# Stick breaking turned round: two sigmoids and a scan along the keys, queries on partitions

**Profiler page.** The page is one execution under the profiler, slowest core; times in us unless marked ns, Lnnn a source line. Parts: engine busy times, 40 slices in busy tenths (PEclk is TensorE's granted clock), DMA queues, the critical chain, the costliest instruction groups (busy, mean ns, idle before and its releaser), DMA issues. The chain is left out here.

```text
span 1105.7 us, 15200 instructions; the slowest of 8 cores (1087.9 to 1105.7 us)
## 1 busy us (share of the span) xinstructions
PE 1005.2 (91%) x6136; PEld 846.1 (77%) x6136; DVE 594.9 (54%) x959; ACT 453.2 (41%) x782; POOL 104.1 (9%) x128
## 2 busy tenths in 40 slices
PE   1779999999999999998999994799999999976977
PEld 1779999999999999998888894687655444435755
DVE  5556556666666655542563204657765666554521
ACT  3423433434333333332435211157766666662220
POOL 0000000000000000000000002123222222211000
PEclk9899999999999999999889996999999999996989
DMA  3522322232222332232224717936321150005110
GB/s 109 181 77 97 124 80 82 96 101 102 84 97 78 124 104 97 96 106 96 87 91 139 190 59 256 227 85 180 97 76 29 29 102 1 1 13 90 45 49 39
DMA packets 60453, 105.38 MB, mean 95 GB/s; under 512 B 9632, under 2 KB 45344, under 8 KB 57824
## 3 DMA queue, kind: packets, MB, share of 16 engines
q1 hardware_dynamic: 60384, 104.42, 31.2%
HBM read 69.73 MB, written 29.16 MB: 89 GB/s over the span
## 5 line engine op out<-in xcount | busy, mean ns | idle before, releaser
L347 PE MATMUL a_chan_ps<-a_h_hi,a_wc_hi 128*128 128x256 f32 x640 | 186.3, 291 | 11.1 <-DVE a_h_lo L141 8.5
L348 PE MATMUL a_chan_ps<-a_h_lo,a_wc_hi 128*128 128x256 f32 x640 | 182.0, 284 | 0.0
L349 PE MATMUL a_chan_ps<-a_h_hi,a_wc_lo 128*128 128x256 f32 x640 | 181.8, 284 | 0.0
L361 PE MATMUL a_tok_ps<-a_wt_hi,a_h_hi 128*128 128x264 f32 (+1 forms) x512 | 160.1, 313 | 7.4 <-DVE a_wt_lo L383 7.3
L362 PE MATMUL a_tok_ps<-a_wt_lo,a_h_hi 128*128 128x264 f32 (+1 forms) x512 | 159.2, 311 | 0.0
L363 PE MATMUL a_tok_ps<-a_wt_hi,a_h_lo 128*128 128x264 f32 (+1 forms) x512 | 159.1, 311 | 0.0
L347 PEld LDWEIGHTS a_chan_ps<-a_h_hi,a_wc_hi 128*128 128x128 f32 x640 | 123.7, 193 | 12.5 <-DVE a_h_lo L141 9.2
L348 PEld LDWEIGHTS a_chan_ps<-a_h_lo,a_wc_hi 128*128 128x128 f32 x640 | 123.8, 193 | 0.4
L349 PEld LDWEIGHTS a_chan_ps<-a_h_hi,a_wc_lo 128*128 128x128 f32 x640 | 123.6, 193 | 0.0
L361 PEld LDWEIGHTS a_tok_ps<-a_wt_hi,a_h_hi 128*128 128x128 f32 x512 | 97.1, 190 | 8.1 <-DVE a_wt_lo L383 7.8
L1129 DVE SCALAR_TENSOR_TENSOR s_e<-s_e,s_z_ps 128x512 f32<-128x512 f32 (+1 forms) x88 | 56.2, 639 | 79.0 <-ACT s_e L991 78.1
(11 more groups left out here) (254 smaller groups left out, 1816.2 us busy)
## 6 DMA issues: line engine op xcount, KB each, us to landing
a_xt<-in_x_view SPq DMA_DIRECT2D x16, 1024.0 KB, 4.9
tok<-a_tok SPq DMA_DIRECT2D x16, 652.0 KB, 3.0
b_w_raw<-in_w_own SPq DMA_DIRECT2D x20, 512.0 KB, 3.5
i_k_space<-ks SPq DMA_DIRECT2D x32, 256.0 KB, 4.3
km<-a_km_tok SPq DMA_DIRECT2D x16, 384.0 KB, 2.7
r_v<-tok SPq DMA_DIRECT2D x3, 1552.0 KB, 15.7
r_km<-km SPq DMA_DIRECT2D x3, 1536.0 KB, 9.6
ks<-a_ks_hi SPq DMA_DIRECT2D x16, 256.0 KB, 2.6
```

The lines of the kernel that those rows point to most:

```text
L347: nc.tensor.matmul(out, wc_hi[:, i, k, :], hi[:, k, :], start=(k == 0), stop=False)
L348: nc.tensor.matmul(out, wc_hi[:, i, k, :], lo[:, k, :], start=False, stop=False)
L349: mm = nc.tensor.matmul(out, wc_lo[:, i, k, :], hi[:, k, :], start=False, stop=(k == KC - 1))
L361: nc.tensor.matmul(out, hi[:, k, t], wt_hi[half][:, k, :], start=(k == 0), stop=False)
```

**Old kernel.**

| what | value |
|---|---|
| timed runs, median of 3 | 1113.49 us (1112.57 to 1113.6) |
| profiled execution, slowest core (core 3) | span 1105.7 us; its page gives no other time of it |
| the 8 cores' spans | 1087.9 to 1105.7 us |
| TensorE busy | 1005.2 us, 91% |
| VectorE busy | 594.9 us, 54% |
| ScalarE busy | 453.2 us, 41% |
| GpSimd busy | 104.1 us, 9% |

**Reference program.**

```python
z = einsum('bhqd,bhkd->bhqk', q_blk, kf) * d ** -0.5
before = key_pos[None, :] < q_pos[:, None]
u = where(before, log_sigmoid(-z), 0.0)
rem = cumsum(u, axis=3, reverse=True) - u
a = where(before, exp(log_sigmoid(z) + rem), 0.0)
out = einsum('bhqk,bhkd->bhqd', a, vf)
```

**Patch.** Queries go on partitions and keys along the row. A unit is one own query tile, one pair of heads and a block of 512 keys: 40 units, 1024 columns each, from the newest block to the oldest. TensorE computes z in plain f32 (no high and low parts, so that keys and queries are no longer split and keys are stored once); ScalarE takes sigmoid(z) and sigmoid(-z); VectorE multiplies up the second backwards along the keys with one scan per head, starting from the value the later block left; GpSimd multiplies the first by the scan's result, shifted by one key; TensorE transposes the weights, ScalarE copies them back, and TensorE multiplies by the values. Units on the diagonal (8 of 40) mask both sigmoids first. The keys and values come in blocks of 512 keys with a ring of three.

```diff
+KEY_BLOCK, KEY_RING = 512, 3
+KEY_BLOCKS, BTILES = SEQ // KEY_BLOCK, KEY_BLOCK // P
+PAIRS = SB_HEADS // 2
...
-                    sp.wait_ge(ks_split, (g + 1) * KS_BLOCKS)
-                    for part, src in enumerate((ks_hi, ks_lo)):
-                        sp.dma_start(A["ks"][part].rearrange("(b p) t -> p b t", p=P)[:, :, at], src[g % 2][:].bitcast(F32)).then_inc(ks_out[g % 2], 16)
+                    sp.wait_ge(ks_kept, (g + 1) * KS_BLOCKS)
+                    sp.dma_start(A["ks"].rearrange("(b p) t -> p b t", p=P)[:, :, at], ks[g % 2][:]).then_inc(ks_out[g % 2], 16)
...
-                    for b in range(KS_BLOCKS):
-                        n = g * KS_BLOCKS + b
-                        dve.wait_ge(ks_hi_done, n + 1)
-                        nc.vector.tensor_tensor(ks_lo[g % 2][:, b, :], chan_ps[:, (g * CHAN_BLOCKS + KM_BLOCKS + b) % 3, 0:GROUP],
-                                                ks_hi[g % 2][:, b, :].bitcast(F32), ALU.subtract).then_inc(ks_split, 1)
...
-                sp.wait_ge(qs_lo_done, 2)
-                inputs.load_queries(sp)
...
-                        nc.scalar.activation(qs_hi[:, m, :], src, ACT.Copy, scale=HEAD ** -0.5).then_inc(kept, 1)
+                        nc.scalar.activation(own["qs"][:, m, :], src, ACT.Copy, scale=HEAD ** -0.5).then_inc(kept, 1)
...
+    def load_block(self, queue, i):
+        tile, b = (KEY_BLOCKS - 1 - i) * BTILES, i % KEY_RING
+        src = self.A["ks"].rearrange("(m p) t -> p m t", p=P)[:, :, tile * P:(tile + BTILES) * P]
+        queue.dma_start(self.keys[b], src).then_inc(self.kv_in[b], 16)
+        queue.dma_start(self.values[b], self.A["tok"][:, tile:tile + BTILES, VS_AT:]).then_inc(self.kv_in[b], 16)
...
+    units = [(i, j, m) for i in range(KEY_BLOCKS) for j in range(OWN) if 2 * j + 1 >= KEY_BLOCKS - 1 - i for m in range(PAIRS)]
...
+    first_of_block = {units_through(i - 1): i for i in range(KEY_BLOCKS)}
+    newest = lambda n: 2 * units[n][1] + 1 == KEY_BLOCKS - 1 - units[n][0]
+    N = KEY_BLOCK
+    ZR, BR, RR, TR, WR, AR = 2, 3, 2, 2, 2, 2
...
+        beta = [sb(f"beta{b}", [P, 2, N]) for b in range(BR)]
+        rest = [sb(f"rest{b}", [P, 2, N]) for b in range(RR)]
+        left = [sb(f"left{b}", [P, 2, N + 2]) for b in range(TR)]
...
+                k = 0
+                for i in range(KEY_RING, KEY_BLOCKS):
+                    sp.wait_ge(z_done, units_through(i - KEY_RING))
+                    sp.wait_ge(av_done, units_through(i - KEY_RING))
+                    inputs.load_block(sp, i)
+                    while k < min(KC, 2 * (i - KEY_RING + 1)):
+                        sp.dma_start(w_out[:, k, :], A["w_out"][:, k, :]).then_inc(w_out_in, 16)
+                        k += 1
                 heads.load_heads(sp)
                 heads.load_rows(sp, 0)
             @block.scalar
             def _(act):
...
+                act.preload_act_table_set("sigmoid_and_others")
+                act.wait_ge(zero_set, 1)
+                nc.scalar.activation(inputs.warm[:], zero[:], ACT.Copy).then_inc(warm_set, 1)
+                def take(n):
+                    if n < UNITS:
+                        z = n % ZR * 2
                         act.wait_ge(z_done, n + 1)
...
+                        if n >= BR:
+                            act.wait_ge(weighed, n - BR + 1)
+                        nc.scalar.activation(beta[n % BR][:], z_ps[:, z:z + 2, :], ACT.Sigmoid).then_inc(beta_done, 1)
+                        if n >= RR:
+                            act.wait_ge(scanned, 2 * (n - RR + 1))
+                        nc.scalar.activation(rest[n % RR][:], z_ps[:, z:z + 2, :], ACT.Sigmoid, scale=-1.0).then_inc(rest_done, 1)
+                def keep_turned(n):
+                    act.wait_ge(turn_done, n + 1)
+                    if n >= AR:
+                        act.wait_ge(av_done, n - AR + 1)
+                    nc.scalar.activation(turned[n % AR][:], t_ps[:], ACT.Copy).then_inc(turned_kept, 1)
+                take(0)
+                take(1)
+                for s in range(UNITS):
+                    take(s + 2)
+                    keep_turned(s)
             @block.tensor
             def _(pe):
...
+                pe.wait_ge(zero_set, 1)
+                for m in range(PAIRS):
+                    nc.tensor.matmul(o_ps[:, m, :], zero[:, 0:P], zero[:], start=True, stop=True)
                 def z(n):
                     if n < UNITS:
...
+                        i, j, m = units[n]
+                        if n in first_of_block:
+                            pe.wait_ge(kv_in[i % KEY_RING], 32 * (i // KEY_RING + 1))
+                        if n >= ZR:
+                            pe.wait_ge(rest_done, n - ZR + 1)
+                        for h in range(2):
...
+                            at = slice(h * HEAD, (h + 1) * HEAD)
+                            mm = nc.tensor.matmul(z_ps[:, n % ZR * 2 + h, :], qs[at, m, j * P:(j + 1) * P], keys[i % KEY_RING][at, m, :], start=True, stop=True)
                         mm.then_inc(z_done, 1)
+                def turn(n):
+                    pe.wait_ge(weighed, n + 1)
+                    if n:
+                        pe.wait_ge(turned_kept, n)
+                    else:
+                        pe.wait_ge(const_in, 48)
+                    for h in range(2):
+                        for c in range(BTILES):
+                            mm = nc.tensor.transpose(t_ps[:, h, c, :], weight[n % WR][:, h, c * P:(c + 1) * P], ident[:])
+                    mm.then_inc(turn_done, 1)
                 def output(n):
...
+                    i, j, m = units[n]
+                    pe.wait_ge(turned_kept, n + 1)
+                    for c in range(BTILES):
+                        for h in range(2):
+                            at = (2 * m + h) * HEAD
+                            mm = nc.tensor.matmul(o_ps[h * HEAD:(h + 1) * HEAD, m, j * P:(j + 1) * P], values[i % KEY_RING][:, c, at:at + HEAD],
+                                                  turned[n % AR][:, h, c, :], start=False, stop=True, skip_group_check=True)
+                    mm.then_inc(av_done, 1)
                 z(0)
                 z(1)
                 for s in range(UNITS):
                     z(s + 2)
...
+                    turn(s)
+                    if s:
+                        output(s - 1)
                 output(UNITS - 1)
             @block.gpsimd
             def _(pool):
+                nc.gpsimd.memset(zero[:], 0.0).then_inc(zero_set, 1)
                 for n in range(UNITS):
...
+                    pool.wait_ge(scanned, 2 * (n + 1))
+                    if n >= WR:
+                        pool.wait_ge(turn_done, n - WR + 1)
+                    nc.gpsimd.tensor_tensor(weight[n % WR][:], beta[n % BR][:], left[n % TR][:, :, 1:N + 1], ALU.mult).then_inc(weighed, 1)
             @block.vector
             def _(dve):
...
+                dve.wait_ge(const_in, 48)
+                def prepare(n):
                     if n < UNITS:
...
+                        i, j, m = units[n]
+                        if newest(n):
+                            dve.wait_ge(beta_done, n + 1)
+                            at = beta[n % BR][:, :, N - P:]
+                            nc.vector.tensor_tensor(at, at, before[:].unsqueeze(1).to_broadcast([P, 2, P]), ALU.mult).then_inc(masked, 1)
+                            dve.wait_ge(rest_done, n + 1)
+                            at = rest[n % RR][:, :, N - P:]
+                            nc.vector.tensor_tensor(at, at, inputs.after[:].unsqueeze(1).to_broadcast([P, 2, P]), ALU.max).then_inc(masked, 1)
+                        if n >= TR:
+                            dve.wait_ge(weighed, n - TR + 1)
+                        last = left[n % TR][:, :, N:N + 1]
+                        if newest(n):
+                            nc.vector.memset(last, 1.0).then_inc(last_set, 1)
+                        else:
+                            dve.wait_ge(carry_done, carried[n])
+                            nc.vector.tensor_copy(last, carry[:, j * PAIRS + m, :].unsqueeze(2)).then_inc(last_set, 1)
+                carried = {n: units.index((units[n][0] - 1, *units[n][1:])) + 1 for n in range(UNITS) if not newest(n)}
+                masked_by = {n: 2 * (at + 1) for at, n in enumerate(n for n in range(UNITS) if newest(n))}
+                prepare(0)
+                for n in range(UNITS):
+                    i, j, m = units[n]
+                    dve.wait_ge(rest_done, n + 1)
+                    dve.wait_ge(last_set, n + 1)
+                    if newest(n):
+                        dve.wait_ge(masked, masked_by[n])
+                    t = left[n % TR]
+                    for h in range(2):
+                        nc.vector.tensor_tensor_scan(t[:, h, 0:N][:, ::-1], rest[n % RR][:, h, ::-1], zero[:], t[:, h, N:N + 1], ALU.mult, ALU.add).then_inc(scanned, 1)
+                    prepare(n + 1)
+                    dve.wait_ge(scanned, 2 * (n + 1))
```

(60 more changed lines are left out.)

248 lines of the change are left out of this document (35 added, 213 removed).

**Effect.**

| | time, median (range) | ratio to before, 95% interval |
|---|---|---|
| before, on the same chip | 1113.03 us (1110.88 to 1113.6) | |
| after | **1046.92 us** (1041.23 to 1047.08) | 0.94 [0.9373, 0.9426] |

What follows compares the result with a forecast made beforehand. TensorE bound the old stage; VectorE scans and GpSimd product in turn would bound the new: 40 x 5.09 us plus head, masks and tail, 220.2 against 264.2 (-44), and -1 for edits: 1113.5 to 1068 us, range 1045 to 1095.

Steps and rivals of the forecast that it cites:

- The decider: New stage: VectorE's scans and GpSimd's product, each reading two SBUF inputs, do not run side by side; 5.09 us a unit.
- ScalarE's cover: New stage: ScalarE's 3.15 us a unit lies beside the scans and product and was costed at nothing.
- T: Period of one unit in the new stage: scans, copy, product and handovers in sequence, 5.09 us, bounds 4.5 to 5.75.
- two scans: VectorE, per unit: two scans of 512 columns at 1.25 us each, 2.5 us.
- copy, handovers: Per unit: 0.15 us for the VectorE copy that goes first and 0.1 for two handovers.
- the lower bound that I gave: Least unit period forecast for the new stage: 4.5 us, from 2.45 + 1.98 + 0.1.
- Head, masks, tail: Stage time outside the 40 periods: 6.5 us before the first scan, 6.7 for diagonal masks, 3.4 after the last product.
- rival 1: New stage: scan and product overlap after all; 1024 us, or 997 with z at 1.0 and few shape changes; chance 0.17.
- about where it was: ScalarE in the new stage: as many columns as the old Exp, Ln, Exp, 126 us in all.
- The edits costed at nothing or -1: Dropping low parts of keys and queries: -1 us; query moves on SP's queue: nothing; later stages as before.
- Rival 2: TensorE's clock falls in the new stage: 1184 us at 0.5, 1132 at 0.6, deciding from mean clock 0.65; chance 0.08.
- Rival 3: GpSimd runs at 3.9 ns a column, so its product takes 4.1 us and the kernel 1140 us; chance 0.04.

Runs made afterwards that it cites:

- same-row runs: Both z products of a unit use the first head's 64 rows: on the changed kernel 1043.2 us, on the version with the second sigmoid in PSUM 1039.8 us.
- TensorE's order turned: On the version with the second sigmoid in PSUM, z of unit s + 3 is issued before the values of s - 1, not behind values: 996.9 us.

**Why the forecast was right in its mechanism and 21 us off.**

**The decider held.** Scans and product shut each other out, and nothing else bounds the unit. This is shown three ways: with the product on VectorE the stage loses 33.5 us, with one scan input in PSUM 38.8, and with both no more than with the first. ScalarE's cover held under a third sigmoid, TensorE's under a z of 1.98 us.

**The step that was mis-sized is T: 5.09 forecast, 4.50 measured**, 0.59 x 40 = 23.6 us of the 25.2 between the 220.2 forecast and the 195.0 of core 4. Its terms:

| term | forecast | measured | why |
|---|---|---|---|
| two scans | 2.5 | 2.25 | alone they take 2.45, and 0.20 of it passes while they are held |
| product | 2.34 | 2.17 | the row taken was another product; 2.17 is inside the bounds 1.98 to 2.52 |
| copy, handovers | 0.25 | 0.08 | both copies (802.05 to 802.33) lie across the product's start (802.21) and the scans' (802.29) |

The first row is a mistake of method: in the earlier trace rows the held instruction of 0.955 us had ended 0.81 after its release, so its fixed start should have been left out of the sum. The copies I had put in line ahead of the scans, where they run in the changeover. T = 4.50 is the lower bound that I gave, but that bound came from other terms (2.45 + 1.98 + 0.1), so that it fits to the digit is luck, and the time lies at the edge of the 1045 to 1095.

**Head, masks, tail**: 6.5, 6.7 and 3.4 forecast. On core 4 the first scan is at 724.0 (6.2 us after the memset), the last product ends at 907.2 + 2.17 = 909.4, which is 3.4 before the end, and 185.4 us lie between, 5.4 over 40 x 4.50. So they are 6.2, 5.4 and 3.4.

**TensorE and ScalarE**: for TensorE 4.0 was taken of 3.2 to 5.2, and 3.1 to 3.3 found. z is 1.13, near the 1.0 of rival 1's second price, and the changes of shape are in the 3.10 already. Either way it stayed within the unit. ScalarE was not "about where it was" with 126 us: the earlier trace rows had 169.4 us, and 118.9 are found. It did not bound the stage in either kernel. The Trainium skill (TensorEngine Tiling (Array Packing), Key Properties) was named there for the independent row halves; the same-row runs agree, 1.13 us on two halves against 1.98 on one.

**The edits costed at nothing or -1.** The stage starts at 710.9 us before and 711.3 after (means of eight cores), so the -1 for the work ahead of it did not show. The later stages, costed as before, took 4.7 us more. Over the runs here that stretch has means from 123.6 to 136.9 us with no order by stage length, so it may be the spread between executions; what sets it was not tried.

**The rivals.** Rival 1 was wrong as a mechanism: a scan does not overlap the product as the kernel stands. Its prices for a kernel without the exclusion were 1024 and 997. With the exclusion taken away the kernel takes 1013, as TensorE needs 3.1 us a unit and not the 4.0 priced; 997 is reached only with TensorE's order turned as well, where the unit is 3.34 against the 3.3 priced. Rival 2: the clock did fall, to 0.79 at the start of the stage and 0.94 over all, and at a unit of 7.07 us to 0.74, without lengthening it; the half that it was priced at was granted in single stretches only, never for the stage. Rival 3: the longest product is 2.27 us. One of its two rows, the 0.90 us for 192 columns, was one that the forecast itself had read as held.

**What to carry to other kernels.**

Before splitting work between VectorE and GpSimd, ask where each input lies: a VectorE scan with both inputs in SBUF and a GpSimd product with two took turns here, so the two engines did the work of one. Putting one input in PSUM, or the product on VectorE, gave 34 to 39 us of stage. In such a chain, add the full length of the first instruction and the second without its fixed start (0.20 us here). And when such a bound is gone, look at the order on the next engine: moving z ahead of the value products took 8.6 us more off the stage.

**What the runs showed of the hardware that I had not expected.**

- GpSimd's operation with one input is slower than its product with two (2.77 against 2.17 us for 1024 columns), yet holds VectorE for 1.04 us only.
- A copy of 2 columns out of SBUF on VectorE waits for a GpSimd product (1.78 us), while a scan of 512 columns with one input in PSUM does not.
- With the scans doubled the granted clock of the stage averages 0.74; transposes behind a wait of 2.33 us run at its lower level, and the z pair that begins at 806.03 is back at the higher.
